# Four reorderings of VectorE work in a two-block transformer kernel

## The edit

Four places get a new order; no instruction is added or removed. (1) In the first block's input projection the split of the first query weights (item 7) moves from chunk 12 to chunk 11, directly behind the low parts of the three query latents; the two key and value latents follow later. On ScalarE item 7 is split ahead of item 6's second half. (2) The eight shift sums move from the middle of the output projection to behind its last residual, four and four around the reciprocal of the norm; the load that overwrites their weights waits for them. (3) The key picks are drawn from one list, three in each of the first two half splits (four and two before), two in each after. (4) The table conversion and the pair sums become two turns of the selection; the first pair step loses its empty turn.

```diff
@@ load_raw
+                if i - NR == IT["w_pq", 0]:
+                    q.wait_ge(dve_mix["shift sum", 7])
@@ scalar_l0
-                if ch == 12:
-                    split_hi(e, q, 7)
-                elif ch == 13:
+                if ch == 13:
...
-                elif ch > 1:
+                elif 1 < ch < 12:
+                    if ch == 11:
+                        split_hi(e, q, 7)
                     split_hi(e, q, ch // 2 + 1, (ch % 2,))
@@ vector_l0
+            def latent_low(chunks):
+                for j in chunks:
+                    hi, lo = CQ(j)
+                    q.wait_ge(act_l0["c", j], dve_l0["c norm", j])
+                    e.tensor_tensor(lo, latent(j), F(hi), ALU.subtract).then_inc(dve_l0.of(("c", j)))
...
-                if ch == 12:
-                    split_lo(e, q, 7)
-                elif ch == 13:
+                if ch == 13:
                     vector_position(e, q, 0)
-                elif ch > 1:
+                elif 1 < ch < 12:
+                    if ch == 11:
+                        latent_low(range(3))
+                        split_lo(e, q, 7)
                     split_lo(e, q, ch // 2 + 1, (ch % 2,))
...
                 if ch == 11:
-                    for j in range(5):
-                        hi, lo = CQ(j)
-                        q.wait_ge(act_l0["c", j], dve_l0["c norm", j])
-                        e.tensor_tensor(lo, latent(j), F(hi), ALU.subtract).then_inc(dve_l0.of(("c", j)))
+                    latent_low((3, 4))
@@ vector_mix
             for m in range(8):
-                if m == 6:
-                    shifted(range(8))
                 split_lo(e, q, IT["w_out", m // 2] + 1, (m % 2,))
...
             plain(7)
+            shifted(range(4))
             split_lo(e, q, IT["w_pq", 1], (0,))
             q.wait_ge(act_mix["root"])
             e.reciprocal(stat_a[:, 0:4], stat_a[:, 0:4]).then_inc(dve_mix.of("recip"))
+            shifted(range(4, 8))
             split_lo(e, q, IT["w_pq", 1], (1,))
@@ vector_pq
-            for h in range(8):
+            picks = [(h, c, t0) for h in range(8) for c in range(2) for t0 in (0, 2)][:-3]
+            for h in range(1, 8):
                 for c in range(2):
-                    if h > 0:
-                        split_lo(e, q, IT["w_pq", h] + 1, (c,))
-                    for g, d in () if h == 0 else ((0, 0), (0, 1)) if h + c == 1 else ((h - 1 + c, 1 - c),):
-                        q.wait_ge(act_pq["s", g, d])
-                        for t0 in (0, 2) if h + c < 8 else (0,):
+                    split_lo(e, q, IT["w_pq", h] + 1, (c,))
+                    for _ in range(3 if h == 1 else 2):
+                        if picks:
+                            g, d, t0 = picks.pop(0)
+                            q.wait_ge(act_pq["s", g, d])
                             pick_keys(e, q, dve_pq, g, d, t0)
@@ dve_choose
                 e.tensor_copy(i16v[:, 0, :, :, 1:16], step).then_inc(dve_u.of("table"))
+            yield
             q.wait_ge(dve_u["table"])
...
-                    yield
+                    if n + h0 > 0:
+                        yield
```

## The computation

```python
# first block (mla_mixer)
c_q, c_kv, k_pe, gate = split(h @ w_in)                  # 384, 256, 64, 1024 columns
q  = (rms_norm(c_q, q_norm) @ w_uq).reshape(B, L, 8, 192)
kv = (rms_norm(c_kv, kv_norm) @ w_ukv).reshape(B, L, 8, 256)
...
# second block, from the mixers on
y = (sigmoid(za) * ya + sigmoid(zb) * yb) @ w_out
x = x + gate1 * y
h2 = rmsnorm(x, norm2_g) * (1 + scale2) + shift2
q = (h2 @ w_q).reshape(B, S, 8, 256)                     # peer_w_q
s1, s2 = q[..., :128] @ sub_keys_1.T, q[..., 128:] @ sub_keys_2.T
v1, i1 = top_k(s1, 16); v2, i2 = top_k(s2, 16)
cand = v1[..., :, None] + v2[..., None, :]               # pairs
best, ci = top_k(cand, 16)
x = x + gate2 * sum_over_chosen(gelu(h2 @ u) * softmax(best) * v)
return rmsnorm(x, final_norm_g)
```

## The kernel as it stood

| what | value |
|---|---|
| time, median of 3 runs | 2073.12 us (2073.03 to 2076.18) |
| profiled execution: its own time | 2075.72 us |
| profiled execution: span | 2074.0 us |
| TensorE matmul (PE) busy | 2038.5 us, 98% |
| VectorE (DVE) busy | 1635.7 us, 79% |
| ScalarE (ACT) busy | 888.6 us, 43% |
| PE waiting on the low split (L311) | 11.2 us in 11 waits |

### One profiled run, no edit

One profiled execution on the slowest core, in us unless ns is written; L12 is line 12 of the kernel. 1 busy time (PEld: TensorE's weight loads), 2 busy tenths in 40 slices (PEclk: granted clock), 3 DMA queues, 4 the chain that ended last, 5 costly groups with the idle time before them and its releaser, 6 DMA issues. The chain is left out here.

```text
span 2074.0 us, 28557 instructions
## 1 busy us (share of the span) xinstructions
PE 2038.5 (98%) x10769; PEld 1764.4 (85%) x10769; DVE 1635.7 (79%) x3082; ACT 888.6 (43%) x1359; POOL 373.9 (18%) x297
## 2 busy tenths in 40 slices
PE   8999999999999999999999999999999999999998
PEld 6777788888877788789999999999998888888886
DVE  5688567666976445799999999888578888888887
ACT  5466445555234423533444444444334343333334
POOL 2000110000000001000222222222223443444440
PEclk9999999999999999999999999999999999999999
DMA  6512135541321122123788989999999999999993
GB/s 238 174 34 72 51 133 191 189 152 71 111 92 41 61 82 102 64 102 117 261 277 281 345 302 314 344 324 339 361 356 394 368 373 372 377 375 368 369 376 138
DMA packets 137432, 471.40 MB, mean 227 GB/s; under 512 B 10112, under 2 KB 59520, under 8 KB 111568
## 3 DMA queue, kind: packets, MB, share of 16 engines
q1 hardware_dynamic: 50512, 309.33, 41.0%
q0 software_dynamic: 36864, 134.23, 16.6%
q10 hardware_dynamic: 49920, 26.01, 4.3%
HBM read 416.97 MB, written 52.43 MB: 226 GB/s over the span
## 5 line engine op out<-in xcount | busy, mean ns | idle before, releaser
L157 PE MATMUL bank<-xhl,whl 128*128 128x384 f32 (+1 forms) x5256 | 1074.0, 361 | 16.6 <-DVE whl L544 8.6
L157 PEld LDWEIGHTS bank<-xhl,whl 128*128 128x128 f32 x5256 | 936.8, 188 | 103.3 <-issue 12.3
L311 DVE TENSOR_TENSOR whl<-raw,whl 128x1024 fp32r<-128x1024 f32 (+2 forms) x389 | 467.2, 1210 | 202.0 <-ACT whl L304 155.9
L157 PE MATMUL bank<-whl,ag 128*128 128x512 f32 x2304 | 526.4, 390 | 0.9 <-issue 0.8
L157 PEld LDWEIGHTS bank<-whl,ag 128*128 128x128 f32 x2304 | 431.4, 188 | 91.7 <-ACT whl L304 2.5
L304 ACT ACTIVATE whl<-raw 128x1024 fp32r<-128x1024 f32 (+2 forms) x389 | 394.2, 1032 | 83.1 <-PE bank L157 74.9
L2313 POOL DMA_INDIRECT row<-in_U_rows,row_at x128 | 149.2, 1166 | 599.3 <-DVE row L2326 431.6
L2313 POOL DMA_INDIRECT row<-in_V_rows,row_at x128 | 180.2, 1407 | 261.1 <-DVE y_tok L2342 231.8
L2342 DVE SCALAR_TENSOR_TENSOR y_tok<-row,row_a,y_tok 128x1024 f32<-128x1024 f32 x127 | 162.4, 1279 | 2.6
L2326 DVE SCALAR_TENSOR_TENSOR row<-row,h_tok 128x1024 f32<-128x1024 f32 x128 | 155.5, 1216 | 1.2 <-DMA row<-in_U_rows,row_at 1.2
L157 PE MATMUL bank<-yhl,whl 128*128 128x512 f32 x588 | 140.2, 395 | 5.5 <-DVE whl L311 5.1
(11 more groups left out here) (287 smaller groups left out, 1759.5 us busy)
## 6 DMA issues: line engine op xcount, KB each, us to landing
raw<-in_U SPq DMA_DIRECT2D x64, 1024.0 KB, 7.6
raw<-in_V SPq DMA_DIRECT2D x64, 1024.0 KB, 7.0
hidden<-h_both SPq DMA_DIRECT2D x32, 768.0 KB, 10.5
gates<-g_stage ACTq DMA_DIRECT2D x12, 2048.0 KB, 22.2
g_ring<-gates SPq DMA_DIRECT2D x32, 768.0 KB, 10.9
h_ring<-hidden SPq DMA_DIRECT2D x22, 768.0 KB, 8.1
raw<-in_w_ada SPq DMA_DIRECT2D x16, 1024.0 KB, 5.2
raw<-in_w_gla SPq DMA_DIRECT2D x12, 1024.0 KB, 4.9
```

Of the source, the lines that this page charges most:

```text
L157: return e.matmul(o, a, b, start=start, stop=stop, skip_group_check=True)
L311: e.tensor_tensor(lo[:, s], src[:, s], F(hi[:, s]), ALU.subtract).then_inc(dve_lo.of((i, half)))
```

## On the chip

Run time stayed within half a per cent, down by 0.28%.

| what | before | after |
|---|---|---|
| time, median (lowest to highest), 11 runs each | 2073.79 us (2072.89 to 2077.55) | 2069.54 us (2065.30 to 2070.95) |
| ratio of after to before | | 0.9972, 95% interval 0.9964 to 0.9980 |
| span of the profiled execution | 2074.0 us | 2068.0 us |
| PE waiting on the low split | 11.2 us in 11 waits | 4.0 us in 6 waits |

The kernel is faster by 0.28%, 5.8 us by the ratio (0.0028 x 2073.8; 4.1 to 7.5 by its interval) and 6.0 us by the spans. The medians of the table differ by 4.25 us, which lies in that interval.

The account below looks back on a forecast made before the run. The prediction took TensorE, busy 98% of the span, as the bound. Its terms, 4.0 - 0.2 + 0.7 + 1.0 = 5.5 us, gave 2067.8 us, range 2065.5 to 2070.4 (faster 0.67, same 0.29, slower 0.04).

Parts of the forecast that it names:

- TensorE sets the time, so only its waits can be won: Whole kernel: TensorE is busy 98% of the span, so the change wins only in four idle times, 6.9 us in all.
- Latents: First block's input projection: an earlier query weights' split removes TensorE's 4.06 us wait; ScalarE and VectorE's rotation limits the gain to 4.0.
- Shift sums: Output projection: the 1.03 us wait goes, but the moved sums delay the modulation to near 843.3 us; 0, or 0.2 lost.
- Key picks: Key picks: three instead of four ahead of one split remove the 0.69 us wait, later turns as before; 0.7 us gained.
- Pair tables: Expert stage: split some 2 us earlier, wait of 1.10 us shrinks to at most 0.1; 1.0 us gained, and it lasts.
- Slower: Strongest slower case: sums delay the modulation by 4.6 us, latents' gain returns as a second-split wait; about 2078 us, slower 0.04.

## Afterwards

### Why the prediction was right in the total and wrong in two of its four parts

The main cause of the gain is the first part: the query weights' split no longer stands behind all five latents on VectorE. With that part alone the attention scores of head 0 began at 107.27 us instead of 112.02 and the kernel took 2070.66 us against 2074.05 before; with only that part undone the wait was back at 3.84 us. By the traces this part gives 4.55 of the 6.36 us by which the kernel is ahead at the second transpose of the expert stage, and the other three together give about 1.9. The times alone do not tell the two apart: this part alone made the kernel 3.7 us faster (1.9 to 5.8), the other three without it 2.9 us (1.0 to 5.0).

- **TensorE sets the time, so only its waits can be won: right.** The matmuls and the VectorE instructions are the same in number, and the gains of the stretches add up to the difference.
- **Latents, 4.0 us, since the split of the query weights can end before TensorE needs it, but the rotation behind it sets the limit: right in the mechanism, and at the lower end of what was measured.** The split now begins at 88.05 us and TensorE goes on at 90.06 with no wait. Its nine rotation products take 2.20 us where they took 3.79, so head 0's query products begin 5.86 us sooner (97.54 against 103.40). Then ScalarE and VectorE, which rotate the query and only afterwards split the next weights, limit it as foreseen: ScalarE's copy of the rotation products began 4.48 us sooner (93.57 against 98.05), the wait for the next weights grew from 0.43 to 1.80 us, and 4.5 us are left when the scores begin (4.55 measured from the last input chunks on). Against the kernel with only this part undone the same stretch gains 4.03 us (28.47 against 32.50), so the 4.0 of the forecast is not shown to be too small.
- **Shift sums, 0.2 us lost, because they would hold up the modulation: wrong.** The stretch from the output projection to the modulated input gained 1.25 us, in the kernel after and equally with the latents' part undone. The step that failed is the estimate that the modulation would begin near 843.3 us on the clock of the trace before. It began at 837.41 in the trace after; adding the 4.45 us by which that trace runs ahead at the output projection, that is 841.86. The term mis-sized was the sums. They were priced at the about 5 us that they took in their old place, where the median one took 0.48 us and a single one 1.50, beside an addition on GpSimd. In their new place the eight take 3.75 us of VectorE's time (831.30 to 833.12 and 834.35 to 836.28). That nearly fits into waits of VectorE of 0.74, 0.77 and 1.92 us which stood there before: from the last residual's low part to the modulation VectorE takes 6.11 us (831.30 to 837.41), where it took 6.05 (837.06 to 843.11). And it gets there 1.31 us sooner on the same clock (835.75 against 837.06), as the sums no longer stand ahead of the last residuals. At 5 us the sums would have put the modulation at 843.1, close to the forecast.
- **Key picks, 0.7 us, as three picks in place of four stand ahead of one split: right, at 0.55.** The wait of 0.69 is gone. What the forecast left out is the next split, whose turn it took to be as before. Six picks stand ahead of the following split as before, so TensorE, now ahead, loses 0.4 us there (its products at 870.87 are 1.20 us behind the start of the key scores, elsewhere it is 0.80).
- **Pair tables, 1.0 us, the wait ahead of a split in the expert stage: wrong, 0.1.** The step that failed is that VectorE would start earlier as well, so that the gain would last. TensorE did run 1.1 us further ahead, but the transpose at 1037.56 needs a table that VectorE makes at the end of its own nearly unbroken work (busy 97.4 of the 100.2 us from the experts' start to that transpose, and 97.5 of 100.3 before). The wait ahead of it grew from 0.84 to 1.87 us. With the pair tables put back, that wait was 0.87 us again, the stretch from the experts' start to the transpose took 100.37 us against 100.24, and the kernel took 2069.32 us against 2069.54.
- **The total, 5.5 us and 2067.8 us: measured 5.8 us by the ratio and 2069.54 us as the median, inside the stated range.** In part this is luck, since the two wrong parts cancelled: the sums brought 1.45 us more than forecast (1.25 against -0.2), the tables 0.9 less. That the spans, 6.0 us apart, agree so well is luck too: the profiled execution before was 1.9 us above its kernel's median (2075.72 against 2073.79), and the stretch from the first scores to the output projection, 677.3 us in both traces, took 674.6 to 679.0 us in four other kernels with the same code there.
- **Slower, to about 2078 us, through a delayed modulation and a second wait for splits: did not happen.** Both waits exist, but they returned 1.37 us in the first stage and nothing at the modulation.

How well the single parts are known: by the traces, within about 0.1 us in the stretches from the output projection on. In the three kernels with the new order of sums and picks, output projection to modulated input took 62.95 to 62.97 us and the expert queries 89.51 to 89.55; in the three with the old order it was 64.19 to 64.22 and 90.05 to 90.07. The sums and the picks were not undone one by one; only the stretch tells them apart. By the times, only the whole, the latents alone and the other three parts together stand clear; one kernel's runs spread over 3.6 to 7.5 us.

### What to carry to other kernels

Follow a removed wait to the next thing that its engine needs, and ask who makes it: if that is the same busy engine, as with the pair tables, the wait only moves; if that engine has idle time of its own there, as with the sums, moved work can be free. Price moved work by its median instruction and not by a sum that includes one long outlier. A wait of some microseconds on TensorE can cost more than its length, since the products behind it may run at a lower clock: here a wait of 4.06 us cost 1.5 us more in the nine products behind it.

### What the runs showed of the hardware that was not expected

**The clock behind a wait.** TensorE's granted clock fell behind some idle times, and not always behind equal ones. Behind the wait of 4.06 us (the kernel before) it was 0.57 for 3.6 us, in a mix of the two levels of 1.2 and 2.4 GHz; with 16 products put into that wait it stayed at 1.00. Behind 2.27 us at 60.23 (the kernel after with the pair tables put back) 24 products took 7.33 us; behind 0.92 us before, 5.72. Behind 1.86 us at 1038.95 (the kernel after with the latents' order put back) 36 products took 8.07 us; behind 1.87 us in the kernel after they took 6.51. The Trainium skill (TensorE: Matmul & The Clock Gate, Part 1: The HAM clock gate) puts it as "the default state is throttled, and activity releases the throttle", with half rate as the idle state. The run that kept TensorE busy through the wait (2.29 us for the nine products against 3.79) agrees with that. The pair of 1.86 and 1.87 us shows that one trace does not settle what a wait will cost.

**Executions differ where no code does.** From the first scores to the output projection the same code took 677.3 us in the traces of before and after, 675.7 with the latents' part alone (782.95 - 107.27), 674.6 with only that part undone (786.23 - 111.61), 679.0 with the pair tables put back (788.04 - 109.03) and 675.6 with the 16 products added (786.38 - 110.75). In the trace of the kernel after the granted clock was 0.83 from 430 to 440 us, and 24 products shortly behind a wait of 1.48 us took 7.32 us (at 434.96); with the latents' order put back the same 24 behind a wait that was again 1.48 us took 5.73 (at 437.96), at 1.00.

**VectorE beside GpSimd.** The one-line summaries of the sums, in the kernel before and then in the kernel after (shortest, median and longest in ns), and GpSimd's addition before:

```profile
L1909 DVE SCALAR_TENSOR_TENSOR L<-raw,ada,L x7: 483/484/1503, 823.2 to 827.3; 128x256 f32<-128x256 f32 x7
```

```profile
L1915 DVE SCALAR_TENSOR_TENSOR L<-raw,ada,L x7: 456/485/485, 831.7 to 835.9; 128x256 f32<-128x256 f32 x7
```

```profile
823.63 1.30 POOL L1933 TENSOR_TENSOR L<-L 128x512 f32<-128x512 f32 x1 [4.15 <-ACT L L1863]
```

The second sum, which began at 823.70, took the 1.50 us and ended only after GpSimd's addition (823.63 to 824.93); in their new place no addition runs on GpSimd, and none takes over 0.485. In two other kernels with the sums in their old place, the seven took 4.62 and 4.63 us, again with an addition of 1.29 to 1.30 us beside the second. The Trainium skill (GPSIMD Engine Reference, section 1, Specifications) says that GpSimd's SBUF interfaces are shared with VectorE, with contention for VectorE instructions with two SBUF inputs. These rows agree; no run here was made to isolate it.
